# A streaming encoder step: three reorderings in latent attention and a new layout for the first weights

### What is the reference?

```python
def ffn_half(x, g, wg, wu, wd):
    h = rmsnorm(x, g)
    return x + 0.5 * ((jax.nn.silu(h @ wg) * (h @ wu)) @ wd)

def mla_project(h, pos, ...):                 # prompt and samples
    cq = rmsnorm(h @ w_dq, q_norm)
    q_nope, q_pe = split(cq @ w_uq); q_pe = rope(q_pe, pos)
    kv = h @ w_dkv
    ckv, kpe = rmsnorm(kv[..., :KV_LORA], kv_norm), rope(kv[..., KV_LORA:], pos)

# prompt: k_nope = ckv @ w_uk, v = ckv @ w_uv, 8 heads, softmax in blocks of 128 queries
# samples: 8 streams, 512 cached rows each
q_lat = q_nope @ w_uk.T
s = [q_lat @ cache_ckv.T + q_pe @ cache_kpe.T, q_lat @ ckv.T + q_pe @ kpe.T]
o = (softmax(s * MLA_SCALE) @ [cache_ckv, ckv]) @ w_uv
x = x + o @ w_o
```

### What does the change do?

1. Output chunk 7 is split whole, right after the root of the latent norm (ScalarE) and after the last query evictions (VectorE). Of chunk 8 ScalarE splits its halves in rounds 2 and 3 of the heads, and VectorE does its halves in heads 2 and 3, between the negated maximum and the wait for the exponentials.
2. ScalarE runs one Exp on a spare column before the first keys, so the table is loaded there. The last rope swap moves up behind the first keys, and the first exponentials move ahead of the value tiles 2 and 3.
3. In the samples' loop, SyncE queues the keys of stream b ahead of the cache rows of stream b - 1 (before: the rows of stream b behind the keys of stream b, and so ahead of the keys of b + 1).
4. The host lays out the first two weight chunks once more, in four pieces each (`w_first`), gate and up side by side, 2 KB in a row per partition. A piece is one DMA where it was two, except for the last piece of each chunk.

```diff
-        def start_sp(sp, ffn):
+        def start_sp(sp):
             for c in (0, 1):
-                cols = slice(c * P, (c + 1) * P)
                 for p in range(PAIRS_X):
                     if c == 0:
                         sp.dma_start(X[:, 2 * p:2 * p + 2, :], a["x"][:, 2 * p:2 * p + 2, :]).then_inc(sem(f"x_in{p}"), 16)
-                    for part, w in enumerate((ffn.wg, ffn.wu)):
-                        at = (part * KD + 2 * p) * P
-                        dst = RAW[:, c, at:at + 2 * P].rearrange("p (k n) -> p k n", k=2)
-                        landed = raw_in[c] if p == PAIRS_X - 1 else sem(f"piece_in{c}{p}")
-                        sp.dma_start(dst, w[:, 2 * p:2 * p + 2, cols]).then_inc(landed, 16)
+                    if p < PAIRS_X - 1:
+                        sp.dma_start(wide(RAW, c, p), a["w_first"][c, p]).then_inc(sem(f"piece_in{c}{p}"), 16)
+                    else:
+                        for part in range(2):
+                            sp.dma_start(wide(RAW, c, p)[:, part, :], a["w_first"][c, p][:, part, :]).then_inc(raw_in[c], 16)
...
-                for b in range(2, DEC_BATCH):
-                    sp.wait_ge(sem("m_sscores"), 2 * (b - 1))
-                    self.load_keys(sp, b)
-                    if b >= NCB:
-                        sp.wait_ge(sem("m_olat"), b - NCB + 1)
-                        sp.dma_start(cc[:, b % NCB, :, :], a["ckv"][b]).then_inc(sem(f"cc_in{b % NCB}"), 16)
+                for b in range(2, DEC_BATCH + 1):
+                    if b < DEC_BATCH:
+                        sp.wait_ge(sem("m_sscores"), 2 * (b - 1))
+                        self.load_keys(sp, b)
+                    if b > NCB:
+                        sp.wait_ge(sem("m_olat"), b - NCB)
+                        sp.dma_start(cc[:, (b - 1) % NCB, :, :], a["ckv"][b - 1]).then_inc(sem(f"cc_in{(b - 1) % NCB}"), 16)
...
                         act.activation(rkv[:, :], var[:, 0:T], ACT.Sqrt).then_inc(sem("m_rkv"), 1)
+                        self.look_act(act, 5)
+                act.wait_ge(sem("eps_set"), 1)
+                act.activation(root_y[:, 0:1], root_y[:, 3:4], ACT.Exp)
...
                 keys(0)
+                swap(4)
+                keys(1)
                 value_tile(0)
-                keys(1)
                 value_tile(1)
-                swap(4)
+                exps(0)
                 value_tile(2)
-                exps(0)
                 value_tile(3)
...
-                    if i < 6:
-                        q = 5 + (i - 2) // 2
-                        c = self.c0 + q + 2
+                    if i < 4:
+                        c = self.c0 + 8
                         part_hi(act, c, c % 2, c // 2, i % 2)
...
+                self.look_dve(dve, 5)
                 turned_by_sin(4)
...
                        .then_inc(sem("m_negmax"), 1)
+                    if h in (2, 3):
+                        part_lo(dve, c0 + 8, (c0 + 8) % 2, 1, h - 2)
                     dve.wait_ge(sem("m_exp"), 2 * (h + 1))
...
-                    if 1 <= h < 5:
-                        q = 5 + (h - 1) // 2
-                        part_lo(dve, c0 + q + 2, (c0 + q) % 2, q - 4, (h - 1) % 2)
...
+    first = np.stack([np.asarray(inputs[f"w_ffn1_{n}"])[0][:, :2 * P] for n in ("gate", "up")])
+    arrays["w_first_dram"] = np.ascontiguousarray(
+        first.reshape(2, KD // 2, 2, P, 2, P).transpose(4, 1, 3, 0, 2, 5).reshape(2, KD // 2, P, 2, 2 * P))
```

More of the change, by code:

```diff
@@ L241, in piece_hi @@
         def piece_hi(act, c, p):
-            act.wait_ge(raw_in[c] if p == PAIRS_X - 1 else sem(f"piece_in{c}{p}"), 32)
+            act.wait_ge(*((raw_in[c], 32) if p == PAIRS_X - 1 else (sem(f"piece_in{c}{p}"), 16)))
             act.activation(wide(WH, c, p), wide(RAW, c, p), ACT.Copy)\
@@ L1839, in _ @@
         def _(sp):
-            start_sp(sp, phases[0])
+            start_sp(sp)
             for ph in phases:
```

### What does the profiler show before the change?

One profiled execution on the slowest core, in us unless ns is written; L12 is line 12 of the kernel. 1 busy time (PEld: TensorE's weight loads), 2 busy tenths in 40 slices (PEclk: granted clock), 3 DMA queues, 4 the chain that ended last, 5 costly groups with the idle time before them and its releaser, 6 DMA issues.

```text
span 1634.0 us, 24798 instructions
## 1 busy us (share of the span) xinstructions
PE 1616.1 (99%) x9414; PEld 1562.7 (96%) x9414; DVE 818.5 (50%) x974; ACT 619.0 (38%) x773; POOL 263.3 (16%) x247
## 2 busy tenths in 40 slices
PE   9999999989999999999999999999999999999998
PEld 9999999968999999999999999898989899999998
DVE  6544344764364443445444344574747485444333
ACT  6333332464354442324444223324243354443321
POOL 0111022521121110221111032102020211111031
PEclk9999999999999999999999999999999999999999
DMA  7444344545244443444444345565565754444342
GB/s 203 123 128 128 111 127 131 168 151 179 60 113 125 128 128 107 130 137 134 122 121 124 106 127 191 185 223 210 204 228 186 246 180 130 122 124 126 106 125 91
DMA packets 344032, 236.44 MB, mean 145 GB/s; under 512 B 8432, under 2 KB 313264, under 8 KB 343856
## 3 DMA queue, kind: packets, MB, share of 16 engines
q1 hardware_dynamic: 343840, 235.75, 47.8%
q10 hardware_dynamic: 144, 0.04, 0.0%
HBM read 214.82 MB, written 20.94 MB: 144 GB/s over the span
## 4 chain that ended last, share of the span: by engine, by line
PE 96%; DVE 2%; ACT 1%; DMA 1%; SPq 0%; issue 0%; DVEq 0%; ACTq 0%
PE bank L158 27%; PE bank L159 27%; PE bank L160 27%; PE bank L1481 1%; PE bank L1480 1%; PE bank L1479 1%; PE bank L345 1%; PE bank L1546 1%; PE bank L1516 1%; PE bank L933 1%; PE bank L1587 1%; PE bank L903 1%; PE bank L907 1%; DMA kt<-kpeT_dram 0%; PE bank L1505 0%; DVE XL L170 0%
## 5 line engine op out<-in xcount | busy, mean ns | idle before, releaser
L128 ACT ACTIVATE WH<-RAW 128x2048 fp32r<-128x2048 f32 (+2 forms) x195 | 329.5, 1692 | 583.5 <-PE bank L160 549.4
L135 DVE TENSOR_TENSOR WL<-RAW,WH 128x2048 fp32r<-128x2048 f32 (+2 forms) x195 | 397.9, 2042 | 277.1 <-ACT WH L128 276.9
L158 PE MATMUL bank<-XH,WH 128*128 128x384 f32 x1376 | 462.9, 336 | 0.0
L160 PE MATMUL bank<-XH,WL 128*128 128x384 f32 x1376 | 459.8, 334 | 0.0
L159 PE MATMUL bank<-XL,WH 128*128 128x384 f32 x1376 | 459.7, 334 | 0.0
L158 PEld LDWEIGHTS bank<-XH,WH 128*128 128x128 f32 x1376 | 258.3, 188 | 4.1 <-issue 2.0
L159 PEld LDWEIGHTS bank<-XL,WH 128*128 128x128 f32 x1376 | 258.4, 188 | 1.0
L160 PEld LDWEIGHTS bank<-XH,WL 128*128 128x128 f32 x1376 | 258.3, 188 | 0.0
L160 PE MATMUL bank<-AH,WL 128*128 128x384 f32 x704 | 235.1, 334 | 0.0
L158 PE MATMUL bank<-AH,WH 128*128 128x384 f32 x704 | 235.1, 334 | 0.0
L159 PE MATMUL bank<-AL,WH 128*128 128x384 f32 x704 | 235.1, 334 | 0.0
(11 more groups left out here) (259 smaller groups left out, 1767.8 us busy)
## 6 DMA issues: line engine op xcount, KB each, us to landing
RAW<-w_ffn_gate_dram SPq DMA_DIRECT2D x86, 512.0 KB, 3.9
RAW<-w_ffn_up_dram SPq DMA_DIRECT2D x86, 512.0 KB, 5.1
RAW<-w_ffn_down_dram SPq DMA_DIRECT2D x64, 384.0 KB, 4.0
RAW<-w_ret_in_dram SPq DMA_DIRECT2D x48, 512.0 KB, 4.7
RAW<-w_ffn_down_dram SPq DMA_DIRECT2D x64, 320.0 KB, 3.3
st<-state_ret_dram SPq DMA_DIRECT2D x32, 512.0 KB, 7.1
new_state_sample_dram<-st SPq DMA_DIRECT2D x32, 512.0 KB, 6.6
RAW<-w_ret_out_dram SPq DMA_DIRECT2D x16, 512.0 KB, 4.0
```

The source lines that it names most:

```text
L128: ins = act.activation(dst(WH), src, ACT.Copy)
L135: ins = dve.tensor_tensor(dst(WL), src, dst(WH).bitcast(F32), ALU.subtract)
L158: pe.matmul(ps, wh, xh, start=first, stop=False)
L160: return pe.matmul(ps, wl, xh, start=False, stop=last)
```

### What were the times without the change?

| | |
|---|---|
| median of three runs | 1635.82 us (1635.22 to 1636.34) |
| the profiled execution, its own time | 1635.74 us |
| its span in the trace | 1634.0 us |
| TensorE matmuls busy | 1616.1 us (99%) |
| VectorE busy | 818.5 us (50%) |
| ScalarE busy | 619.0 us (38%) |
| GpSimd busy | 263.3 us (16%) |
| granted TensorE clock, mean | 0.999 of full |
| DMA, mean over the span | 145 GB/s |

### What was predicted before the run?

TensorE's work was taken to set the end, with only its waits to win: attention 3.9 + samples 2.9 + start 0.6 = 7.4 us, so 1635.8 becomes about 1628.4 us; range 1626.6 to 1631.0, faster 0.90.

### What happened to the run time?

The edit saved 0.51% of the run time.

The changed kernel takes 1627.58 us (median of five runs, 1627.31 to 1628.31); the kernel before, timed beside it, 1635.82 us (1635.22 to 1636.58). The ratio is 0.9949, with a 95% interval of 0.9937 to 0.9962: faster by about 8 us, or half a per cent.

The account below looks back on a forecast made before the run.

Parts of the forecast that it names:

- The bound and the path: Whole kernel: TensorE, busy 1616.1 of 1634.0 us, sets the end; the change leaves nearly all its work alone, only waits can be won.
- The feared way to gain nothing: Split beside latent root delays last query chunk's evictions and keys, cache rows late: about 1634 us; within 0.2% 0.08, slower 0.02.
- Attention: Transposes at L825 wait 4.9 us for probabilities; table load and half splits moved away, about 1.0 stays: gain 3.9 us.
- the remaining 1.0 us: Attention transposes at L825: about 1.0 of 4.9 us stays, since two heads still carry a 0.96 us half on ScalarE.
- Samples: Scores at L903 wait 3.0 us for keys queued behind cache rows; sent one step earlier they land in time: gain 2.9 us.
- The strongest other cause: Samples, rival in the splits-alone experiment: earlier splits clear the queue, keys' wait under 1 us, kernel about 1629.5 us; no chance given.
- Start: First weight pieces: each loses one 0.47 us issue, the second comes up to 0.9 us earlier; bandwidth shared, gain taken as 0.6 us.

### Why the sum came out right, and where its terms did not

**What made the kernel faster.** TensorE's waits at two places were removed or cut short. In the prompt's attention, TensorE waited for the first probabilities behind a chain on ScalarE, and in four later heads for probabilities behind half splits of output weights: this gave 4.48 us of the 7.46 by which the traces differ (1.26 up to the first transpose of probabilities, 3.22 in the heads). In the samples it waited for keys that stood behind cache rows in SyncE's queue: 3.54 us. (The start gave back 0.56 us.) Each was made alone in the kernel before, which took 1635.31 us: the moved splits gave 1632.14 us, the new order of table load, swap and exponentials 1633.45 us, and the keys ahead of the cache rows 1632.44 us. The new weight layout alone gave 1635.80 us. These four differences (3.17, 1.86, 2.87 and -0.49) sum to 7.4 us; the whole change, in its own comparison, gave 8.2.

**The bound and the path.** That TensorE's own work stays and only its waits can be won was right: 9414 matmuls in both, and behind the samples both traces take the same 1213.6 us to the end. The feared way to gain nothing, that the whole split beside the latent root holds back query evictions and keys until TensorE waits for them, did not come: between 300 us and the first transpose of probabilities no other wait of TensorE's matmuls is listed, and with the splits moved alone the stretch to that transpose took 334.48 us against 334.51.

**Attention: right mechanism, too small.** The prediction gave it 3.9 us, from 4.9 us of waits of the matmuls less 1.0 expected to stay. The waits did fall to 1.0, yet the time between TensorE's own events fell by 4.48 us. The step that was mis-sized is the reading of the wait from the matmul row. A matmul's modelled end reaches into the wait behind it: a transpose behind a wait is recorded just as its weight load starts, while the matmul ahead still counts as busy. The weight loads' row shows 6.9 us of waits before and 2.1 after, a difference of 4.8; the truth lies between the two rows. The moved splits alone shortened the heads from 19.99 to 16.76 us, so they, and not the earlier first exponentials, carry this stretch.

**What stayed of that wait stayed for another reason.** The prediction expected the remaining 1.0 us in the two heads that still hold a half split. One of them keeps 0.24 us. The other 0.80 us is in the first head. The whole split on VectorE runs at the same time as GpSimd's rope sums, and a pair of these takes 4.00 us instead of 2.06; the last pair is so pushed back onto the scaling of the first probabilities, which takes 2.08 us. With the order of table load, swap and exponentials changed but the split left where it was, that scaling took 1.24 us (1.00 in the kernel before, 0.55 in the later heads), the first wait was 0.25 us and that stretch gained 1.78 us instead of 1.26. So the two pieces take about half a microsecond from one another. The prediction had looked for harm from this split, but to evictions and keys and not here.

**Samples: right, again too small.** Predicted 2.9 us, measured 3.54, and 3.56 with the queue's order changed alone. The matmul row showed 3.0 us of waits for keys and the weight loads' row 3.7, the same gap as above. The strongest other cause, that earlier splits free the queue for the keys, was wrong: with the splits moved alone the wait for keys was still 2.0 us, and the samples' stretch only 0.4 us shorter than in the two runs that changed the order of exponentials or the weight layout alone.

**Start: the step that failed.** The prediction took fewer issues for earlier data and counted 0.6 us of gain. There was none: the kernel with the layout alone took 1635.80 us against 1635.31, a ratio of 1.0000 (0.9991 to 1.0009), and TensorE began the second piece at 9.84 and 10.09 us with the new layout against 9.17 to 10.02 in four executions with the old. The issue was not what the piece waited for. Its last issue did begin earlier, at 2.56 us instead of 3.17 (0.6 us and not 0.9, as a merged issue took 0.56 to 0.68 us where two single ones took 0.42 to 0.47 each), yet the piece landed no earlier. With the old layout and twice as many issues, it was issued 1.8 us later and landed only 0.7 us later; with the new layout and the transfers behind it held back, it landed about 1 us earlier (one execution each). Between 2 us, where the packets begin, and 8 us the DMA engines moved 287 and 293 GB/s with the new layout and 280 to 297 with the old, 93 to 97% busy. That the pieces share one rate, to which a merged issue adds nothing, is the reading that fits these runs. Whether the layout costs a few tenths is left open; the interval allows it either way.

**The total.** 1628.4 us was forecast and 1627.58 measured, but by the traces two terms were too small by 0.6 us each and the third too large by 1.2, about what they lacked together. That the total came within 0.8 us is therefore in part luck.

**What neither the prediction nor these two traces contain.** In three of the six traces that keep the first wait of 2.0 us, TensorE's granted clock fell behind it to 0.50 of full (1.2 of 2.4 GHz) for 3.4 us, and the heads took 20.72 to 20.74 us instead of 19.99. The kernel before was traced in an execution without this fall. Its 33 timed executions list a mean clock of 0.999 in 20 (median 1635.06 us) and of 0.998 in 13 (1635.94), as the three traces with the fall do; with the new order of table load, swap and exponentials alone all 11 list 0.999, and with the whole change all 5. So the shorter first wait seems to save this loss as well, about 0.35 us in the mean (an estimate: 0.88 us in 13 of 33); no run separates it from the wait itself.

### What carries over to other kernels?

Size a wait of TensorE from the weight loads' row as well as from the matmuls', and best from the distance between two of TensorE's own events, since a matmul's modelled end hid 0.2 to 0.4 us of each wait here. In a queue with two kinds of loads, send first the one with fewer buffers and the earlier use: here the keys (two buffers) ahead of the cache rows (four) were worth 3.5 us. Look at the granted clock behind a wait before two executions of one stretch are compared. Before counting an issue saved at the start, look whether the DMA engines are already busy from the first packet on; then a merged issue may bring nothing, as here, while fewer bytes in flight behind the piece brought it forward by about 1 us. Fewer bytes ahead of it were not tried.

### What did the runs show of the hardware?

VectorE and GpSimd hold one another up. The subtraction of a whole chunk on VectorE takes 2.29 us in the mean of its form and took 2.89 us beside GpSimd's rope sums; of these one took 2.94 us, where the median is 0.99. That happened in both kernels that have the whole split at this place and in none of the others. The scaling of probabilities takes 285 to 374 ns in the later heads and took up to 1149 ns in the first (up to 870 ns in the kernel before), where GpSimd was at work. The Trainium skill, page "SBUF — State Buffer", section "SBUF: two separate sides", says that VectorE, in its two-port modes or with two SBUF inputs (the latter only against a GpSimd instruction that reads SBUF), and GpSimd take a shared pair of ports as an exclusive lock for a whole instruction, so that one fully blocks. The trace agrees: the long sum ended 0.9 us after the split had, as if begun about then.

A switch of ScalarE to the table of Exp took 1.28 us, and the next instruction began 0.02 us behind it in the kernel after. The Trainium skill, page "ScalarE: Activation LUTs", section "What ACT_TABLE_LOAD costs", gives about 1283 ns for the load, with which the trace agrees, and a further drain of about 1380 ns, which these rows do not show; by the rows a switch costs 1.3 us here.

The granted clock of TensorE is not the same in every execution. Behind the first wait for probabilities (2.0 us by the matmuls' row, 2.4 by the weight loads') it fell from 1.00 to 0.50 of full with the keys ahead of the cache rows alone (344.6 to 348.0 us), with the new weight layout alone (345.7 to 349.1) and with that layout and the later pieces held back (346.4 to 349.8). It stayed at 1.00 behind the same wait in the kernel before, with the splits moved alone and with the start's issues doubled. Where that wait was 0.80 or 0.25 us, in the kernel after and with the new order of table load, swap and exponentials alone, it stayed at 1.00 in the one trace of each.

With the new layout SyncE's second to fourth issues took 0.56 to 0.68 us where those of the old layout took 0.42 to 0.47, and between 4 and 5 us the engines moved 210 to 224 GB/s in three executions, against 274 to 303 in four with the old. Why is open.
